# Far attention groups by pairs of heads, and 16x16 block inverses in two gathered sets, in a two-block transformer kernel

## The chip, the cores and the metric

The kernel runs on one core of one Trainium2 chip, as one program. The metric is the device time of one execution in microseconds (us): three executions of the kernel before took 3214.34, 3220.05 and 3222.51 us, so the median is 3220.05 us.

## The reference, cut to what matters

A sequence of 512 tokens of width 1024 goes through `first_block` (two layers of retention, forgetting attention and RWKV-7 side by side, then a feed-forward) and `second_block` (one layer of dilated window attention and a gated delta rule side by side, then a mixture of experts). Three pieces are touched by the change.

RWKV-7 is a recurrence over tokens, one state for each of 4 heads:

```python
sa = jnp.einsum('bhvk,bhk->bhv', state, a_t)
state = (state * w_t[:, :, None, :] + sa[..., None] * b_t[:, :, None, :]
         + v_t[..., None] * k_t[:, :, None, :])
```

The kernel computes it in chunks of 128 tokens: for each of 4 chunks x 4 heads, 16 in all, it needs the inverse of a 128x128 matrix, one plus a strictly triangular one.

The delta rule needs the same kind of inverse, for 8 heads in two halves of 4; the kernel takes chunks of 128 tokens here too, so each half has 16 matrices:

```python
a_mat = jnp.where(tril_strict, jnp.einsum('nbhid,nbhjd->nbhij', kbeta, kc) * decay_mat, 0.0)
t_mat = lax.linalg.triangular_solve(eye + a_mat, jnp.broadcast_to(eye, a_mat.shape),
                                    left_side=True, lower=True, unit_diagonal=True)
```

Window attention has three groups of 8 heads of 64 columns, with (window, dilation) of (128, 1), (512, 4) and (2048, 16). Query t sees t, t-d, ... back to t-window:

```python
scores = jnp.where(valid, scores, -jnp.inf)
m = jnp.max(scores, axis=-1, keepdims=True)
e = jnp.exp(scores - m)
denom = jnp.sum(e, axis=-1)
o = jnp.einsum('brhnqk,brhnkd->brhnqd', e, vb) / denom[..., None]
```

In groups 1 and 2 (the far ones) a tile of 128 queries needs a single tile of 128 keys; in group 0 it needs two.

## The kernel before, in words

TensorE runs one long stream of projections, called the flow: for every weight tile three matmuls (lines L370, L371, L372: head by head, rest by head, head by rest of numbers split in two), into PSUM banks 6 and 7 in turn. Weights come in pieces of up to 1024 columns; ScalarE makes each piece's head (`flow_head`, L389) and VectorE its rest (`flow_rest`, L400), and VectorE empties the banks (L1560 `sgf` in the first block, L1803 `pad` in the second, where the convolution of the delta rule follows on L1807, L1812, L1820, L1824). Everything else is side work, written in three functions a stage (`tensor_part`, `vector_part`, `scalar_part`), one for each engine. Between its steps such a function calls `flow.pe(at(x))`, `flow.dve(at(x))` or `flow.act(at(x))`, which puts the flow's own instructions of that engine up to the share x of the stage in the queue. So the order on each engine is fixed when the program is built, each queue runs in order, and one instruction that waits holds up everything behind it, the flow too.

The stages touched, each in the first block twice (layers 0 and 1) or in the second block's delta rule twice (halves 0 and 1):

- `rwkv_pairs` (L1038) makes with 8 groups of fp32 matmuls the matrices `g_all` (masked by VectorE, L1087, 16 times) and apart from them, with 4 short matmuls for each two heads (L1076), the lower-triangular operand `low`, kept by ScalarE (L1101).
- `delta_pairs` (L2302) makes 4 times, once for each head of the half, a 128x512 `low_t` (L2389) of 4 matrices.
- `base_inverse` (L1118) inverts the 16x16 blocks on the diagonal. ScalarE starts 8 DMAs out of `low` (L1135, each 16 rows x 16 matrices x 16 columns), one DMA brings all blocks back one to a lane of a 128x256 tile (L1138), VectorE solves all 128 at once in 15 steps of two instructions (L1167, L1169), one DMA takes them away (L1141), and 8 more put them back into the diagonal of `low` (L1145).
- `rwkv_inverse` (L1182) and `delta_inverse` (L2410) then build the whole inverses from the blocks, in two sets of 8 matrices and three levels, on TensorE (L1222 to L1250, L2449 to L2480), with copies on ScalarE and sums on VectorE. L1222 and L2449, the first transposes of a set, need the blocks back (L1267, L2497).
- `window_group` (L1975) does one attention group: for each of 8 heads logits (L2011, 4 matmuls), mask and top (L2071, L2075) on VectorE, exponentials (L2093) on ScalarE, the turn of the result (L2021), the values' turn (L2030, once for two heads), and the product with the values (L2041, 4 matmuls into one half of bank 4), which VectorE copies out for two heads together (L2085). L2144 opens the mixing of the three groups.

## Time and profile before

| | |
|---|---|
| median of three executions | 3220.05 us |
| the profiled execution's own time | 3221.36 us |
| its span, first to last instruction | 3219.5 us |
| mean granted TensorE clock | 0.956 |
| PE busy | 2927.7 us, 91% |
| VectorE (DVE) busy | 1704.0 us, 53% |
| ScalarE (ACT) busy | 1255.0 us, 39% |

Busy time is that in which an engine runs an instruction; what it lacks to the span is idle time, and a row of the timeline shows in square brackets how long the engine was idle before that instruction and which instruction's end it waited for. A timeline row gives the start in us from the span's start, the length in us (`x8` are eight instructions in a row together), the engine, the line of the source, and output <- inputs. A matmul's length is longer than the distance to the next one, as they overlap. PEld is the loading of weights, ACTq and SPq are DMAs being issued by ScalarE and SyncE. The granted clock of a stretch is a share of full speed.

### The profile page before, as it was taken

The numbers are of one execution on the slowest core, as the hardware profiler recorded it, in microseconds if no ns is written. First come the engines' busy times: TensorE is split into PE (matmuls) and PEld (weight loads), VectorE is DVE, ScalarE is ACT, GpSimd is POOL, SyncE is SP. The second block draws the span as 40 slices with busy tenths as digits, with TensorE's granted clock in tenths as the row PEclk, the third lists the DMA queues.
The fourth block names the chain that finished last, engine by engine and source line by source line (L and its number), as shares of the span: only waits on it lengthen the run. The fifth ranks groups of instructions, "written<-read, shape, count | busy, mean of one in ns | idle before, by whom it ended". The sixth has DMA issues, their size and how long they took to land.

```text
span 3219.5 us, 35407 instructions
## 1 busy us (share of the span) xinstructions
PE 2927.7 (91%) x13998; PEld 2307.8 (72%) x13998; DVE 1704.0 (53%) x2469; ACT 1255.0 (39%) x1913; POOL 14.8 (0%) x22
## 2 busy tenths in 40 slices
PE   6998899999999988999999999997779789969997
PEld 5566677888886666778888877765467677858886
DVE  3455535555334564355554334446575545449995
ACT  3233233333222342334332334453434424348883
POOL 0000000000000000000000000000000000000000
PEclk9998899999999989999999999998889889989998
DMA  4111112333331112122333321111111112359981
GB/s 160 46 40 62 41 38 95 99 95 96 95 126 60 43 50 56 33 89 92 98 98 112 98 92 53 60 52 41 33 40 34 36 37 79 100 197 357 400 334 59
DMA packets 96180, 307.70 MB, mean 96 GB/s; under 512 B 25744, under 2 KB 31760, under 8 KB 84240
## 3 DMA queue, kind: packets, MB, share of 16 engines
q1 hardware_dynamic: 69056, 284.88, 26.1%
q10 hardware_dynamic: 24368, 11.12, 1.2%
q0 software_dynamic: 2592, 9.44, 0.8%
q8 instruction: 112, 1.84, 0.2%
q14 instruction: 52, 0.43, 0.0%
HBM read 296.49 MB, written 8.91 MB: 95 GB/s over the span
## 4 chain that ended last, share of the span: by engine, by line
PE 78%; DVE 9%; ACT 5%; issue 4%; DMA 2%; ACTq 1%; POOL 0%; POOLq 0%; DVEq 0%
PE bank L370 19%; PE bank L372 18%; PE bank L371 18%; PE bank L365 2%; PE bank L367 2%; PE bank L366 2%; ACT flow_head L389 2%; DVE flow_rest L400 1%; PE bank L1929 1%; PE bank L2011 1%; DMA h_rows<-tokens 1%; PE bank L2041 1%; PE bank L2462 1%; PE bank L1232 1%; DVE dn L1812 1%
## 5 line engine op out<-in xcount | busy, mean ns | idle before, releaser
L400 DVE TENSOR_TENSOR flow_rest<-flow_raw,flow_head 128x1024 fp32r<-128x1024 f32 (+2 forms) x372 | 438.5, 1179 | 954.6 <-ACT flow_head L389 954.6
L370 PE MATMUL bank<-h_head,flow_head 128*128 128x512 f32 x2144 | 900.0, 420 | 28.8 <-DVE flow_rest L400 24.5
L371 PE MATMUL bank<-h_rest,flow_head 128*128 128x512 f32 x2144 | 847.3, 395 | 0.0
L372 PE MATMUL bank<-h_head,flow_rest 128*128 128x512 f32 x2144 | 846.9, 395 | 0.0
L389 ACT ACTIVATE flow_head<-flow_raw 128x1024 fp32r<-128x1024 f32 (+2 forms) x372 | 379.1, 1019 | 717.5 <-PE bank L372 669.4
L370 PEld LDWEIGHTS bank<-h_head,flow_head 128*128 128x128 f32 x2144 | 411.2, 192 | 150.8 <-issue 62.5
L371 PEld LDWEIGHTS bank<-h_rest,flow_head 128*128 128x128 f32 x2144 | 410.9, 192 | 92.1 <-issue 16.3
L372 PEld LDWEIGHTS bank<-h_head,flow_rest 128*128 128x128 f32 x2144 | 409.3, 191 | 89.1
L370 PE MATMUL bank<-ff_head,flow_head 128*128 128x512 f32 x352 | 136.9, 389 | 0.0
L371 PE MATMUL bank<-ff_rest,flow_head 128*128 128x512 f32 x352 | 136.9, 389 | 0.0
L372 PE MATMUL bank<-ff_head,flow_rest 128*128 128x512 f32 x352 | 136.9, 389 | 0.0
L400 DVE TENSOR_TENSOR flow_rest<-ring,flow_head 128x1024 fp32r<-128x1024 f32 x90 | 107.7, 1221 | 20.3 <-ACT flow_head L389 17.2
L400 DVE TENSOR_TENSOR late_rest<-ring,late_head 128x1024 fp32r<-128x1024 f32 x88 | 105.1, 1220 | 2.3 <-ACT late_head L389 0.4
L389 ACT ACTIVATE flow_head<-ring 128x1024 fp32r<-128x1024 f32 x90 | 94.7, 1061 | 21.5 <-PE bank L367 20.5
L389 ACT ACTIVATE late_head<-ring 128x1024 fp32r<-128x1024 f32 x88 | 93.3, 1062 | 19.5 <-PE bank L367 14.7
L370 PE MATMUL bank<-yh,flow_head 128*128 128x512 f32 x96 | 44.8, 467 | 43.5 <-DVE sgf L1560 43.5
L370 PE MATMUL bank<-mh,flow_head 128*128 128x512 f32 x192 | 77.1, 401 | 7.1 <-DVE mr L1591 5.5
L1658 ACT ACTIVATE ff_head<-ff_up 128x512 fp32r<-128x512 f32 x44 | 27.9, 633 | 138.1 <-DVE ff_up L1654 138.1
L2093 ACT ACTIVATE win_pr<-win_lg,minus_top 128x128 f32<-128x128 f32 (+1 forms) x96 | 40.8, 426 | 96.0 <-DVE minus_top L2075 96.0
L371 PEld LDWEIGHTS bank<-ff_rest,flow_head 128*128 128x128 f32 x352 | 66.1, 188 | 13.8
L372 PEld LDWEIGHTS bank<-ff_head,flow_rest 128*128 128x128 f32 x352 | 66.1, 188 | 13.7
L370 PEld LDWEIGHTS bank<-ff_head,flow_head 128*128 128x128 f32 x352 | 66.1, 188 | 13.6
(603 smaller groups left out, 4291.1 us busy)
## 6 DMA issues: line engine op xcount, KB each, us to landing
flow_raw<-in_w_in SPq DMA_DIRECT2D x176, 512.0 KB, 3.5
ring<-in_experts SPq DMA_DIRECT2D x84, 1024.0 KB, 7.2
flow_raw<-in_w_gate_up SPq DMA_DIRECT2D x88, 512.0 KB, 3.5
flow_raw<-in_w_down SPq DMA_DIRECT2D x32, 512.0 KB, 3.6
flow_raw<-in_w_out SPq DMA_DIRECT2D x24, 512.0 KB, 3.5
flow_raw<-in_paths SPq DMA_DIRECT2D x24, 256.0 KB, 2.7
flow_raw<-in_w_down SPq DMA_DIRECT2D x16, 384.0 KB, 3.1
flow_raw<-in_path_b SPq DMA_DIRECT2D x8, 512.0 KB, 3.5
```

The source lines that it names most:

```text
L365: nc.tensor.matmul(ps[bank][:, :], head, wh[:, c:c + S], start=start, stop=False)
L366: nc.tensor.matmul(ps[bank][:, :], head, wr[:, c:c + S], start=False, stop=False)
L367: last = nc.tensor.matmul(ps[bank][:, :], rest, wh[:, c:c + S], start=False, stop=stop)
L370: nc.tensor.matmul(ps[u.bank][:, :], wh[:, c:c + P], head, start=start, stop=False)
L371: nc.tensor.matmul(ps[u.bank][:, :], wh[:, c:c + P], rest, start=False, stop=False)
L372: last = nc.tensor.matmul(ps[u.bank][:, :], wr[:, c:c + P], head, start=False, stop=stop)
L389: nc.scalar.activation(self.parts_of[p.slot][0][:, 0:p.words], p.raw, ACT.Copy).then_inc(self.heads, 1)
L400: nc.vector.tensor_tensor(self.parts_of[p.slot][1][:, 0:p.words], p.raw, f32(self.parts_of[p.slot][0][:, 0:p.words]), ALU.subtract).then_i ...
L1232: last = nc.tensor.matmul(BX[c][:, m * P:m * P + n], CT[c][:, m, :], T[c][:, m, 0:n], start=True, stop=True)
L1812: ins = nc.vector.scalar_tensor_tensor(dst, k.pad[:, b, j:j + S], tap[:, j:j + 1], dst, ALU.mult, ALU.add)
L1929: nc.tensor.matmul(ps[j % 4][:, :], sums, sq[:, j % slots, :], start=True, stop=True).then_inc(*summed.up())
L2093: last = nc.scalar.activation(pr[:, u % 2, b * w * P:(b + 1) * w * P], lg[:, u % 2, b * w * P:(b + 1) * w * P], ACT.Exp, bias=k.minus_top[ ...
```

## The change

The separate product `low` is gone, with its copies. After every fourth matrix of `g_all` (or after each head's `low_t`) VectorE gathers the blocks itself: a product with the mask of the diagonal blocks and a reduction over the 8 block columns, to 128x64 (`base_take`). The 16 matrices go in two sets of 8, each with one DMA out, one in, one away and one back. Each set is solved on 64 lanes, so there are 30 solve instructions a set. Set 0 is sent and solved while the pairs are still being made; set 1 is sent once set 0's solve is over and solved between the levels of set 0's inverse. One function, `triangular_inverse`, serves both blocks.

```diff
-            for u, b, jn in two:
-                last = nc.tensor.matmul(ps[4 + u % 2][:, (h0 // 2) * P:(h0 // 2) * P + P], ar[b:b + HD, jn, 0, :],
-                                        bt[b:b + HD, jn, :], start=True, stop=True)
-            if h0 == 2:
-                last.then_inc(*lows.up())
             flow.pe(at(.2 + .8 * (u0 + 2) / 16))
 
     def vector_part():
         flow.dve(at(.1))
         mask = const["before_upto"].unsqueeze(1).to_broadcast([P, 2, 256])
+        base_clear(k, base)
         for u in range(16):
             v.wait_ge(*pairs.at(u + 1))
             nc.vector.tensor_tensor(g_all[:, u, :].rearrange("p (a n) -> p a n", a=2),
                                     ps[u % 4][:, :].rearrange("p (a n) -> p a n", a=2), mask, ALU.mult).then_inc(*masked.up())
+            if u % 4 == 3:
+                v.wait_ge(*masked.at(u + 1))
+                base_take(k, base, u // 4, g_all[:, u - 3:u + 1, 0:P], const["own_block"])
             flow.dve(at(.2 + .8 * (u + 1) / 16))
+            if u >= 12:
+                base_solve(k, base, 0, 4 * (u - 12), 4 * (u - 11))
...
-        for n in range(NT):
-            flow.act(at(.2 + .2 * (n + .9)))
-            a.wait_ge(*lows.at(n + 1))
-            for q in range(2):
-                last = nc.scalar.activation(low[:, 4 * n + q:4 * n + q + 3:2, :],
-                                            ps[4 + q][:, 0:256].rearrange("p (u t) -> p u t", u=2), ACT.Copy)
-            last.then_inc(*kept.up())
+        flow.act(at(.6))
+        base_out(k, base, 0, dram)
+        flow.act(at(.8))
+        base_in(k, base, 0, dram)
...
+def base_take(k, base, n, mats, own_block):
+    nc = k.nc
+    k.dve_chain(nc.vector.tensor_tensor(base.spread, mats, own_block.unsqueeze(1).to_broadcast([P, 4, P]), ALU.mult))
+    nc.vector.tensor_reduce(base.own[:, 4 * n:4 * n + 4, :], base.spread.rearrange("p u (b j) -> p u j b", j=BASE), AX.X,
+                            ALU.add).then_inc(*base.taken.up())
...
+def base_out(k, base, i, dram):
+    k.a.wait_ge(*base.taken.at(2 * i + 2))
+    k.a.dma_start(dram["blocks"][i].rearrange("u b i j -> (b i) u j"), base.own[:, 8 * i:8 * i + 8, :]).then_inc(
+        *base.blocks_left.up(16))
...
@@ in triangular_inverse: vector_part, then scalar_part
             for l in range(L0, LV - 1):
+                if i == 0:
+                    base_solve(k, base, 1, 8 * (l - L0), 8 * (l - L0 + 1))
...
+        flow.act(at(.1))
+        base_out(k, base, 1, dram)
+        base_away(k, base, 0, dram)
+        flow.act(at(.2))
+        base_in(k, base, 1, dram)
+        base_back(k, base, 0, dram)
...
@@ in window_group
+        def logit_two(c):
...
+            for b in range(4):
+                for h in range(2):
+                    r = slice(h * HD, (h + 1) * HD)
+                    last = nc.tensor.matmul(ps[h][:, b * P:(b + 1) * P], q[r, c, b * P:(b + 1) * P], kk[r, c, b * P:(b + 1) * P],
+                                            start=True, stop=True)
...
+            for c in range(5):
+                if c < 4:
+                    logit_two(c)
+                flow.pe(at((c + .5) / 5))
+                if c < 4:
+                    values(c)
+                if c:
+                    turn(2 * c - 2)
+                    turn(2 * c - 1)
+                flow.pe(at((c + 1) / 5))
+                if c:
+                    apply_two(c - 1)
...
@@ in delta_pairs: vector_part, in the loop over the heads and behind it
+            v.wait_ge(*lowered.at(h + 1))
+            base_take(k, base._replace(spread=dl[:, h % 2, :].rearrange("p (u t) -> p u t", u=4)), h, mine(k.low_t, h),
+                      const["own_block"])
+            if h == 2:
+                base_solve(k, base, 0, 0, 5)
+        base_solve(k, base, 0, 5, BASE)
```

How the order moves. ScalarE, RWKV layer 0, from the last copies of the pairs stage to the first copy of the inverse, before:

```order
L389 ACTIVATE flow_head<-flow_raw 128x512
L1101 ACTIVATE low<-bank 128x2x128 x2
L1565 ACTIVATE sgf<-sgf 128x512
L1101 ACTIVATE low<-bank 128x2x128 x4
L1135 DMA blocks<-low 16x16x16 x8
L389 ACTIVATE flow_head<-flow_raw 128x1024
L1138 DMA spare_lanes<-blocks 128x256
L1565 ACTIVATE sgf<-sgf 128x512
L389 ACTIVATE flow_head<-flow_raw 128x1024
L1141 DMA blocks_back<-spare_lanes 128x256
L1145 DMA low<-blocks_back 16x16x16 x8
L389 ACTIVATE flow_head<-flow_raw 128x512
```

And after (`base_own` holds the gathered blocks, `base_given` the lanes, `base_solved` their inverses):

```order
L390 ACTIVATE flow_head<-flow_raw 128x512
L1135 DMA blocks<-base_own 128x8x16
L1579 ACTIVATE sgf<-sgf 128x512
L1141 DMA base_given<-blocks 64x256
L390 ACTIVATE flow_head<-flow_raw 128x1024
L1135 DMA blocks<-base_own 128x8x16
L1147 DMA blocks_back<-base_solved 64x256
L1579 ACTIVATE sgf<-sgf 128x512
L390 ACTIVATE flow_head<-flow_raw 128x1024
L1141 DMA base_given<-blocks 64x256
L1153 DMA base_own<-blocks_back 128x8x16
L390 ACTIVATE flow_head<-flow_raw 128x512
```

The copies of `low` are gone, the first DMA out stands one head and one `sgf` earlier, and where 8 DMAs stood there are one or two; set 1's way out shares the queue with set 0's way back.

VectorE at the end of the same pairs stage, before:

```order
L1087 TENSOR_TENSOR g_all<-bank,table_b 128x512 x7
L1152 MEMSET spare_lanes 128x256
L1153 MEMSET spare_lanes 128x16
L400 TENSOR_TENSOR flow_rest<-flow_raw,flow_head 128x1024
L1560 TENSOR_TENSOR sgf<-bank,root 128x512
L1579 SCALAR_TENSOR_TENSOR sgf<-sgf,bank 128x512
L1583 TENSOR_TENSOR acc<-acc,sgf 128x512
L1167 TENSOR_TENSOR spare_lanes<-spare_lanes 128x15
```

And after:

```order
L1080 TENSOR_TENSOR g_all<-bank,table_b 128x512
L1128 TENSOR_TENSOR base_spread<-g_all,table_b 128x512
L1129 TENSOR_REDUCE base_own<-base_spread 128x64
L1173 TENSOR_TENSOR base_term<-base_given,base_solved 64x39
L1176 TENSOR_TENSOR base_solved<-base_solved,base_term 64x13x3
L1173 TENSOR_TENSOR base_term<-base_given,base_solved 64x28
L1176 TENSOR_TENSOR base_solved<-base_solved,base_term 64x14x2
L1173 TENSOR_TENSOR base_term<-base_given,base_solved 64x15
L1176 TENSOR_TENSOR base_solved<-base_solved,base_term 64x15
L401 TENSOR_TENSOR flow_rest<-flow_raw,flow_head 128x1024
L1574 TENSOR_TENSOR sgf<-bank,root 128x512
```

The split of the weights (L400, now L401) and the emptying of bank 7 (L1560, now L1574) stood ahead of the solve; now the last mask, the fourth gathering and the last steps of set 0's solve stand ahead of them.

VectorE in delta half 0, from the last `low_t` on, before (the solve starts right behind these rows):

```order
L2386 TENSOR_TENSOR ai_t<-bank,dl 128x4x128
L2389 TENSOR_TENSOR low_t<-bank,dl 128x4x128
L1812 SCALAR_TENSOR_TENSOR dn_1_186<-pad,pk_53,dn_1_186 128x512 x3
L1152 MEMSET spare_lanes_196 128x256
L1153 MEMSET spare_lanes_196 128x16
L1824 SCALAR_TENSOR_TENSOR dn_1_186<-sgf_179,dn_1_186 128x512
L400 TENSOR_TENSOR flow_rest<-flow_raw,flow_head 128x1024
L1803 TENSOR_TENSOR pad<-bank,root 128x512
```

And after, from the last three steps of the solve:

```order
L1173 TENSOR_TENSOR base_term_201<-base_given_199,base_solved_200 64x39
L1176 TENSOR_TENSOR base_solved_200<-base_solved_200,base_term_201 64x13x3
L1173 TENSOR_TENSOR base_term_201<-base_given_199,base_solved_200 64x28
L1176 TENSOR_TENSOR base_solved_200<-base_solved_200,base_term_201 64x14x2
L1173 TENSOR_TENSOR base_term_201<-base_given_199,base_solved_200 64x15
L1176 TENSOR_TENSOR base_solved_200<-base_solved_200,base_term_201 64x15
L1827 SCALAR_TENSOR_TENSOR dn_1_189<-pad,pk_53,dn_1_189 128x512 x3
L1839 SCALAR_TENSOR_TENSOR dn_1_189<-sgf_182,dn_1_189 128x512
L401 TENSOR_TENSOR flow_rest<-flow_raw,flow_head 128x1024
L1818 TENSOR_TENSOR pad<-bank,root 128x512
```

The three `pad` steps of the convolution, the split and the emptying of bank 7 stood ahead of the solve; now the whole solve of set 0 and four gatherings stand ahead of them.

TensorE in far group 2, with the numbers of the banks, before:

```order
L2021 MATMUL bank2<-base_table_52,win_pr_165 128x128 x4
L2041 MATMUL bank4<-win_pt_166,win_v_167 64x128 x4
L2030 MATMUL bank5<-base_table_52,win_2_2_163 128x128 x4
L370 MATMUL bank7<-h_head_50,flow_head_55 128x512
L371 MATMUL bank7<-h_rest_51,flow_head_55 128x512
L372 MATMUL bank7<-h_head_50,flow_rest_56 128x512
L370 MATMUL bank7<-h_head_50,flow_head_55 128x512
L371 MATMUL bank7<-h_rest_51,flow_head_55 128x512
L372 MATMUL bank7<-h_head_50,flow_rest_56 128x512
L2011 MATMUL bank0<-win_2_1_162,win_2_0_161 128x128 x4
```

And after:

```order
L373 MATMUL bank7<-h_head_50,flow_rest_56 128x512
L2081 MATMUL bank4<-win_pt_169,win_v_170 64x128 x8
L2069 MATMUL bank0<-win_2_1_165,win_2_0_164 128x128
L2069 MATMUL bank1<-win_2_1_165,win_2_0_164 128x128
L2069 MATMUL bank0<-win_2_1_165,win_2_0_164 128x128
L2069 MATMUL bank1<-win_2_1_165,win_2_0_164 128x128
L2069 MATMUL bank0<-win_2_1_165,win_2_0_164 128x128
L2069 MATMUL bank1<-win_2_1_165,win_2_0_164 128x128
```

Logits of one head went to one bank in a row; now two heads' logits alternate between bank 0 and bank 1, and one group of 8 matmuls (L2081) serves two heads with the values, where two groups of 4 stood.

## Rows read from the trace of the kernel before

**Rows 1.** The page: the chain that ended last, by engine.

```profile
PE 78%; DVE 9%; ACT 5%; issue 4%; DMA 2%; ACTq 1%; POOL 0%; POOLq 0%; DVEq 0%
```

**Rows 2.** Stretches: length, then each engine's busy time, granted clock, DMA share, GB/s.

```profile
318.00:344.00 26.00, 24.46 (x158) 18.39 (x159) 14.12 (x22) 7.18 (x15) 0.00 (x0) 1.00 0.16 52
2152.00:2192.00 40.00, 39.76 (x213) 31.33 (x214) 23.73 (x33) 23.20 (x68) 0.00 (x0) 0.96 0.13 40
2192.00:2222.00 30.00, 22.70 (x115) 17.07 (x114) 18.85 (x24) 12.16 (x31) 0.00 (x0) 0.89 0.17 53
2344.00:2386.00 42.00, 41.67 (x256) 37.54 (x257) 33.64 (x62) 11.60 (x17) 0.00 (x0) 0.95 0.15 42
2524.00:2567.00 43.00, 37.94 (x240) 34.35 (x241) 27.63 (x52) 13.25 (x18) 0.00 (x0) 0.92 0.15 40
```

**Rows 3.** Timeline of PE, RWKV stages: start, length, engine, line, operation, [idle before, releaser].

```profile
351.92 0.80 PE L370 MATMUL bank<-yh,flow_head 128*128 128x512 f32 x1 [4.38 <-DVE sgf L1560]
...
368.45 2.32 PE L1222 MATMUL bank<-base_table,bt 128*128 128x128 f32 x8 [8.02 <-DVE bt L1267]
...
393.27 2.32 PE L1222 MATMUL bank<-base_table,bt 128*128 128x128 f32 x8 [3.04 <-DVE bt L1267]
...
1275.07 1.11 PE L1222 MATMUL bank<-base_table,bt 128*128 128x128 f32 x4 [7.54 <-DVE bt L1267]
```

**Rows 4.** Timeline of VectorE and ScalarE, RWKV layer 0, through the inverse of 16x16 blocks.

```profile
343.69 1.29 DVE L1087 TENSOR_TENSOR g_all<-bank,table_b 128x512 f32<-128x512 f32 x2 [0.89 <-PE bank L1066]
...
350.04 1.23 DVE L400 TENSOR_TENSOR flow_rest<-flow_raw,flow_head 128x1024 fp32r<-128x1024 f32 x1 [4.51 <-ACT flow_head L389]
...
353.10 0.17 DVE L1167 TENSOR_TENSOR spare_lanes<-spare_lanes 128x15 f32<-128x15 f32 x1
...
360.13 0.18 DVE L1169 TENSOR_TENSOR spare_lanes<-spare_lanes 128x15 f32<-128x15 f32 x1
...
362.07 3.83 ACTq L1145 DMA_DIRECT2D low<-blocks_back  x8
```

**Rows 5.** The tile blocks_back: shortest, median and longest landing.

```profile
DMA to landing us min/median/max: 1.6/2.1/3.7
```

**Rows 6.** Groups by line, 1900:2220: a VectorE reduction over 128x512.

```profile
L2075 DVE TENSOR_REDUCE minus_top<-win_lg 128x4 f32<-128x512 f32 x16 | 11.0, 688 | 0.5
```

**Rows 7.** Timeline of PE: four kinds of small matmuls and what starts behind them.

```profile
331.91 0.39 PE L1076 MATMUL bank<-bt,ar 64*128 64x128 f32 x4
332.23 0.50 PE L370 MATMUL bank<-h_head,flow_head 128*128 128x512 f32 x1
...
2158.54 1.16 PE L2011 MATMUL bank<-win,win 64*128 64x128 f32 x8
2159.62 0.50 PE L370 MATMUL bank<-h_head,flow_head 128*128 128x512 f32 x1
...
2166.57 1.09 PE L2041 MATMUL bank<-win_pt,win_v 128*64 128x128 f32 x8
...
208.15 1.09 PE L704 MATMUL bank<-fox_pt,v_tok 128*64 128x128 f32 x16
```

**Rows 8.** Timeline of PE, the last far attention group: its waits.

```profile
2194.47 1.71 PE L2041 MATMUL bank<-win_pt,win_v 128*64 128x128 f32 x8 [2.14 <-DVE win L2085]
...
2209.13 1.06 PE L2041 MATMUL bank<-win_pt,win_v 128*64 128x128 f32 x8 [1.87 <-DVE win L2085]
...
2219.69 2.72 PE L2144 MATMUL bank<-base_table,minus_top 128*8 128x128 f32 x12 [3.29 <-DVE win L2085]
```

**Rows 9.** Timeline, delta halves: VectorE ahead of the first inverse, then PE in both halves.

```profile
2379.76 0.68 DVE L2389 TENSOR_TENSOR low_t<-bank,dl 128x512 f32<-128x512 f32 x1
...
2388.99 0.58 PE L370 MATMUL bank<-h_head,flow_head 128*128 128x512 f32 x1 [2.01 <-DVE pad L1803]
...
2406.20 2.32 PE L2449 MATMUL bank<-base_table,inv_tt 128*128 128x128 f32 x8 [12.63 <-DVE inv_tt L2497]
...
2585.19 2.32 PE L2449 MATMUL bank<-base_table,inv_tt 128*128 128x128 f32 x8 [12.98 <-DVE inv_tt L2497]
```

More of the change, by code:

```diff
@@ L13 @@
 import numpy as np
+from collections import namedtuple
 from contextlib import ExitStack, contextmanager
@@ L2044, in apply @@
             last.then_inc(*applied.up())
[L2046 to L2056 removed]
+        def logit_two(c):
+            if c == 0:
+                pe.wait_ge(*k.qk_done.at(8))
+            else:
+                pe.wait_ge(*masked.at(2 * c))
+            for b in range(4):
[3 more added lines that the diff above has]
+                                            start=True, stop=True)
+                    if b == 3:
+                        last.then_inc(*logits.up())
```

383 lines of the change are left out of this document (145 added, 238 removed).

## The prediction

> **What bounds the kernel now.** I read the chain of waits first: TensorE holds 78% of it [rows 1], so a microsecond counts only if TensorE works less or waits less. So I went to TensorE's timeline for its waits, and looked in the stretches [rows 2] at how much room the engines beside it have there. Three kinds of place are touched.
>
> In RWKV layer 0 TensorE waits 4.38 us at 351.92 for bank 7, which VectorE empties only after its split, and that waits for a head behind 8 DMAs at the head of ScalarE's queue; then 8.02 us at 368.45 for the inverted blocks, and 3.04 at 393.27 between the sets [rows 3]. Layer 1 has the same pattern (7.54 us at 1275.07). In the delta halves it waits 12.63 and 12.98 us for the blocks [rows 9]. In far group 2 it waits 2.14, 1.87 and 3.29 us for VectorE's copy of a result [rows 8], which in a single queue stands behind split, mask and convolution.
>
> **Passes of small matmuls.** An fp32 matmul is two passes in the trace. Four passes of L1076, heads in alternate halves of the contraction rows, take 332.23 - 331.91 = 0.32 us, 0.08 each; eight passes of L2011, all in one half, take 2159.62 - 2158.54 = 1.08 us, 0.135 each, with the same 128 columns [rows 7]. So alternate row halves overlap. For the product with the values, L2041 needs 1.09 us for 8 passes into one column half, and L704 1.09 us for 16 in alternate halves [rows 7]. The change makes both pairs alternate. The Trainium skill ("TensorEngine Tiling (Array Packing)", Theoretical Speedup) gives up to 2x where a dimension is at most 64; the rows show 1.7x and 2x. Its Gotcha 1 says that row tiles can't use one PSUM bank together; the logits go to two banks, but the values' product goes to one, in column halves, and L704 shows that this overlaps; by the page's rule read for columns too, the values would keep their old cost and the sum would be 6 us less.
>
> **Far group 1.** Logits: 8 x 1.08 = 8.6 become 4 x 16 x 0.08 = 5.1 us, -3.5. Values: 8 x 1.02 (1.09 less the overlap with the next) = 8.2 become 3 x 1.03, since the last of the four now stands behind the last flow of the stage, in the shadow of a wait on ScalarE for the next norm: -5.1. No wait lies in this stage. Sum -8.6. Bounds: 0, if nothing overlaps, and -10.
>
> **Far group 2.** The same -8.6 of TensorE work; the waits of 2.14 and 1.87 go, since there are half as many meetings and each copy has a fifth of the stage instead of a tenth; and the slow clock behind them goes: the granted clock of this stretch is 0.89 against 0.96 ahead of it [rows 2], about 0.7 us. That is -13.2. But VectorE's 24 + 15 us of work [rows 2] must now fit in 51 us instead of 64, in the same queue order as the splits. I take -13; bounds -17 (the 3.29 goes too) and -4 (VectorE holds up TensorE in each of the five steps).
>
> **RWKV inverses.** Removed: 8 x 0.32 us of TensorE in the pairs stage, -2.6 us [rows 7]; 8 ScalarE copies; 8 + 8 DMAs of which each row names 3.8 us at the head of ScalarE's queue for 8 [rows 4]. Added on VectorE: 4 gatherings, each a product and a reduction of 128x512; a reduction of that size is 688 ns [rows 6] and a product half of the 1.29 us of two [rows 4], so 1.3 to 1.5 with the wait between, 5.8 us; and another solve. A solve took 353.10 to 360.31 = 7.2 us for 30 instructions [rows 4] on 128 lanes; their length goes with the elements of a lane, so on 64 lanes I take the same 7.2 for each set.
>
> VectorE has 26 - 14.1 = 11.9 us free in the pairs stage [rows 2] but gets all four solve pieces behind the 13th mask. From there: the 13th mask ends near 340.5 (the pairs run 2 us ahead by then), three pieces of 1.8 to 2.1 us and three masks of 0.6 to 348.4, the gathering to 349.9, the last three steps to 351.1, then the split 1.2 and the emptying 0.6. Bank 7 is free at about 353.5, 1.6 later than before: the first wait grows from 4.4 to about 8.5, as TensorE comes 2.6 earlier. It costs nothing if the blocks are back by the time that TensorE has run its 30 flow matmuls, 7 to 9 us: away at 351.2, landed 353.3, back issued behind a head at 358.0, landed 360.5, first product of the inverse at 361.6, behind a split. So the first transposes start at about 362.9 instead of 368.45: -5.5. The solve of set 1 lies between the levels, 4 us on VectorE ahead of the sum of the first level: +0.9 of new waits, but ScalarE no longer issues 8 DMAs and set 1 has the same work: I take -5.9 at 393.27. Layer 1 the same: -12 for both. Bounds per layer: -9 (nothing of the bank 7 wait is left) and 0 (a landing 1.6 us later in each of four transfers).
>
> A landing of 16 KB takes 1.6, in the median 2.1, at most 3.7 us [rows 5]. The new transfer has 1024 rows of 64 bytes, 64 KB, as four of the old ones. I take 2.5.
>
> The Trainium skill ("DMA: Bandwidth & Descriptors", Specifications) wants rows of at least 512 bytes for full rate and calls shorter ones read-modify-write; the change keeps 64-byte rows and puts them in one DMA. No row of one such DMA of 64 KB exists here; if its landing grew four times with its rows, the sum below would lose what rival B says.
>
> **Delta half 0.** VectorE is busy 33.6 of 42 us in the pairs stage, against 27.6 of 43 in half 1 [rows 2]. Behind the last `low_t` at 2379.76 [rows 9] it had three convolution steps, a split and the emptying of bank 7, with idle time between, and TensorE went on at 2388.99. Now: three gatherings and five solve steps ahead push that `low_t` to about 2386, the fourth gathering to 2387.6, ten steps of the solve 4.9 to 2392.5, the convolution 2.9, the split 1.1 and the emptying: 2397.5 to 2398.5, +9 to +9.5. Behind it stand 36 flow matmuls in place of 12 in front of the transposes, so the wait of 12.63 shrinks to almost nothing: transposes at about 2408.5 instead of 2406.2, +2.3, and behind them set 1's transfers and solve steps, which find VectorE busy with the convolution: +3.2 more. Sum +5.5; bounds 0 and +12.
>
> **Delta half 1.** The same edit with 9 us more room: the bank 7 wait is about 8 us, but the transposes start at about 2581.5 instead of 2585.19 [rows 9]. -3.4; bounds -7 and +3.
>
> **Sum.** -8.6 - 13.0 - 12.0 + 5.5 - 3.4 = -31.5. The profiled execution took 3221.4, so 3189.9; the median of the runs is 1.3 lower. I say 3190.
>
> **Rivals.**
> (A) VectorE becomes the bound. Each stage of the change packs more or the same VectorE work in less time, and where a queue is full each wait moves on to the emptying of a bank. For it: 0.79 busy in far group 2 afterwards, 0.80 in delta half 0 before. Against: VectorE idle for 15.4 of the 43 us before the inverse of half 1 and for 11.9 of the 26 in RWKV's pairs stage [rows 2]. Then far group 2 gives -7, the RWKV layers -4 each, delta half 0 costs 8, half 1 gives 1: -8.6 - 7 - 8 + 8 - 1 = -16.6: 3205.
> (B, slower) The 64 KB transfers land late. Four of them stand in a row before a set's first transposes, set 0's way back and set 1's way out share ScalarE's queue, and a head of the flow stands behind each wait. The gain of the inverses and windows, 31.5 us, over 4 x 4 transfers is 2.0 us each: with landings of 4.5 us instead of 2.5 the change is worth nothing, with 5.5, if none is hidden, 16 x 3.0 - 31.5 = +16.5: 3238. For it: 3.7 us has been seen when 8 small ones ran together; against: that was their last one, with as many rows.
> (C) The pairs of matmuls don't overlap, since two fp32 passes of one matmul stand next to each other: passes cost 0.135 and 0.1275 as before and logits give 3.5 back a group and six heads' values 6.1 - 3.1 = 3.0: +13 on the sum, 3203. Against: [rows 7] are fp32 as well.
> (D) The emptying of bank 7 isn't late, because ScalarE and VectorE have less to wait for than I counted: the growth of the first wait (4 us a layer) and delta's +5.5 vanish: 3176.
>
> **How the numbers follow.** Forecast (3182 to 3197) 0.46; A (3198 to 3212) 0.22; C 0.08; D 0.14; B 0.06; the rest 0.04 on the slow side. The measurement tells 0.3%, 9.7 us, from no change: faster is below 3210.4. That holds for the forecast, D, C and four fifths of A: 0.86; within 0.3%: 0.08; slower 0.06. The range takes the forecast, D, C and most of A: 3174 to 3208.
>
> **What would show it.** In the changed profile: logits of two heads in 1.3 us and the product with the values in 1.03; no wait over 1 us inside far group 2; first transposes of RWKV at a wait near 0, with 8 to 9 us at bank 7 just before; a delta half 0 that is longer than before and a half 1 that is shorter; landings of the 64 KB transfers between 2 and 3 us. I am wrong if these landings are over 4 us, if far group 2 stays over 57 us, or if the bank 7 wait of an RWKV layer is over 11 us.

## The result, and the profile after

The changed kernel takes 3207.72 us in the median of 11 runs (3199.31 to 3219.59), the kernel before 3219.79 us (3214.34 to 3234.20, 11 runs): a ratio of 0.9960, 95% interval 0.9944 to 0.9976. The interval leaves out 1: it is faster by about 13 us, where 30 were forecast. The median lies in the forecast's range of 3174 to 3208, by 0.3 us, at the end that was there for rival A. The profiled execution took 3209.15 us against 3221.36.

The page of the changed kernel: busy time by engine, and the chain that ended last [rows 1].

```profile
PE 2914.3 (91%) x13934; PEld 2296.8 (72%) x13934; DVE 1752.0 (55%) x2621; ACT 1247.3 (39%) x1897; POOL 14.8 (0%) x22
...
PE 75%; DVE 12%; ACT 5%; issue 5%; DMA 2%; ACTq 0%; POOL 0%; POOLq 0%; DVEq 0%
```

TensorE's share of the chain fell from 78% to 75% and VectorE's rose from 9% to 12%: the new gatherings and solve steps stand partly on the path.

TensorE in the RWKV layers, timeline of the changed kernel (start, length, engine, line, operation, idle before and releaser), the answer to [rows 3]:

```profile
351.68 0.80 PE L371 MATMUL bank<-yh,flow_head 128*128 128x512 f32 x1 [8.58 <-DVE sgf L1574]
352.28 0.63 PE L372 MATMUL bank<-yr,flow_head 128*128 128x512 f32 x1
352.70 0.63 PE L373 MATMUL bank<-yh,flow_rest 128*128 128x512 f32 x1
...
356.76 0.40 PE L371 MATMUL bank<-h_head,flow_head 128*128 128x512 f32 x1
357.00 0.40 PE L372 MATMUL bank<-h_rest,flow_head 128*128 128x512 f32 x1
...
367.09 2.00 PE L1244 MATMUL bank<-kt,spare_a 128*128 128x64 f32 x16 [0.62 <-ACT kt L1304]
...
385.55 2.32 PE L1218 MATMUL bank<-base_table,spare_a 128*128 128x128 f32 x8 [3.90 <-DVE spare_a L1267]
...
1260.58 0.80 PE L371 MATMUL bank<-yh,flow_head 128*128 128x512 f32 x1 [8.58 <-DVE sgf L1574]
...
1275.99 2.00 PE L1244 MATMUL bank<-kt,spare_a 128*128 128x64 f32 x16 [1.11 <-ACT kt L1304]
...
1296.01 2.32 PE L1218 MATMUL bank<-base_table,spare_a 128*128 128x128 f32 x8 [3.87 <-DVE spare_a L1267]
```

The wait for bank 7 is 8.58 us (forecast 8.5) in both layers, and the first transposes have none. Read the starts of the plain rows, not their lengths: behind the long wait the matmuls follow each other every 0.42 us, and from 356.5 on every 0.24. That is TensorE's granted clock, 1.2 and then 2.4 GHz.

VectorE just ahead of that wait's end: fourth gathering, last solve step, split, emptying of bank 7.

```profile
347.00 0.69 DVE L1128 TENSOR_TENSOR base_spread<-g_all,table_b 128x512 f32<-128x512 f32 x1
347.73 1.00 DVE L1129 TENSOR_REDUCE base_own<-base_spread 128x64 f32<-128x512 f32 x1
...
349.73 0.18 DVE L1176 TENSOR_TENSOR base_solved<-base_solved,base_term 64x15 f32<-64x15 f32 x1
349.82 1.21 DVE L401 TENSOR_TENSOR flow_rest<-flow_raw,flow_head 128x1024 fp32r<-128x1024 f32 x1
350.96 0.67 DVE L1574 TENSOR_TENSOR sgf<-bank,root 128x512 f32<-128x512 f32 x1
```

A gathering takes 1.7 us, not 1.3 to 1.5: its reduction is 1.00 us, where the one of [rows 6] over as many elements is 0.69. That one reads neighbours; this one reads every 16th value, 64 bytes apart. The Trainium skill ("SBUF — State Buffer", the note on cachelines) says that a read that goes to another 16-byte line each time pays a penalty, so that fp32 can be strided freely only up to 4 values; the two rows agree, at 1.45 times.

Those two rows differ in one more thing, 64 results a lane against 4, so how much of the 1.45 is the stride isn't told apart.

The last far group, TensorE, which answers to [rows 7] and [rows 8]:

```profile
2158.54 1.09 PE L2081 MATMUL bank<-win_pt,win_v 128*64 128x128 f32 x16
2159.57 1.16 PE L2069 MATMUL bank<-win,win 64*128 64x128 f32 x16
...
2190.43 1.09 PE L2081 MATMUL bank<-win_pt,win_v 128*64 128x128 f32 x16 [1.75 <-ACT win_pt L2161]
...
2197.41 2.72 PE L2214 MATMUL bank<-base_table,minus_top 128*8 128x128 f32 x12 [5.88 <-DVE win L2140]
```

And VectorE ahead of the last wait:

```profile
2193.97 2.33 DVE L1827 SCALAR_TENSOR_TENSOR dn<-pad,pk,dn 128x512 f32<-128x512 f32 x3 [0.79 <-ACT dn L1822]
2196.21 1.05 DVE L2140 COPY win<-bank 128x512 f32<-128x512 f32 x1
```

Sixteen passes now take the time of eight, for the logits and for the product with the values: 2159.57 - 2158.54 = 1.03 us, as forecast. But the last copy of the stage stands behind three steps of the convolution, and TensorE waits 5.88 us for it, where it waited 3.29.

The delta halves: first VectorE's load in the pairs stage of half 0 (length, then busy time of PE, PEld, DVE, ACT, POOL, granted clock, DMA share, GB/s), the answer to [rows 2].

```profile
2321.00:2368.00 47.00, 42.65 (x256) 37.42 (x257) 40.73 (x81) 11.47 (x18) 0.00 (x0) 0.95 0.12 37
```

Then TensorE's waits in both halves, the answer to [rows 9]:

```profile
2353.85 1.16 PE L2415 MATMUL bank<-dn,dn 128*128 128x128 f32 x8 [2.11 <-DVE ai_t L2458]
...
2358.96 1.16 PE L2429 MATMUL bank<-kb,dn 128*128 128x128 f32 x8 [0.98 <-DVE kb L2442]
...
2377.42 0.79 PE L371 MATMUL bank<-h_head,flow_head 128*128 128x512 f32 x1 [8.44 <-DVE pad L1818]
...
2387.74 2.32 PE L1218 MATMUL bank<-base_table,inv_tt 128*128 128x128 f32 x8 [5.82 <-DVE inv_tt L1267]
...
2413.89 0.66 PE L1218 MATMUL bank<-base_table,inv_tt 128*128 128x128 f32 x4 [1.60 <-DVE inv_tt L1267]
...
2556.51 0.80 PE L371 MATMUL bank<-attn_head,flow_head 128*128 128x512 f32 x1 [7.76 <-DVE sgf L1857]
...
2574.24 2.87 PE L1244 MATMUL bank<-inv_x,inv_tt 128*128 128x64 f32 x16 [1.54 <-ACT inv_x L1304]
...
2595.91 2.32 PE L1218 MATMUL bank<-base_table,inv_tt 128*128 128x128 f32 x8 [3.88 <-DVE inv_tt L1267]
```

In half 0 VectorE is nearly full (40.7 of 47 us), and TensorE waits for it in the pairs stage already, 2.11 and 0.98 us, before it meets bank 7 and the inverse.

The landings of the 64 KB transfers, shortest, median and longest: first the two kinds with 1024 rows of 64 bytes (a set's gathered blocks on their way out of `base_own`, and its inverses on their way back in), then the way in to `base_given`, which has 64 rows of 1 KB.

```profile
DMA to landing us min/median/max: 2.1/2.3/3.8
...
DMA to landing us min/median/max: 2.0/2.8/3.5
```

The second trace of the changed kernel has one landing of 4.2 us among its 32, the way back of set 0 in RWKV layer 0, and its first transposes don't wait for it either. Rival B needed 4.5 us in all of them: it is out.

**Where the time went.** The same matmul of the weight flow can be found in every trace; the time from one to another is a stretch that can be compared. Averages over the traces of all kernels here that share that part unedited (4 to 12 traces each; us; "low" is how much of it TensorE spent at 1.2 GHz):

| stretch | before (low) | changed (low) | difference | forecast |
|---|---|---|---|---|
| far group 1 | 102.3 (6.8) | 89.6 (3.5) | -12.7 | -8.6 |
| far group 2 | 93.1 (21) | 82.7 (21) | -10.4 | -13.0 |
| RWKV layer 0, pairs and inverse | 123.6 (19) | 121.3 (22) | -2.3 | -6 |
| RWKV layer 1, pairs and inverse | 105.2 (17) | 102.0 (20) | -3.2 | -6 |
| the 123 us behind layer 1's inverse | 123.5 (7) | 126.2 (14) | +2.7 | 0 |
| delta half 0 | 155.3 (23) | 163.2 (24) | +7.9 | +5.5 |
| delta half 1 | 147.9 (28) | 147.1 (31) | -0.8 | -3.4 |
| sum | | | -18.8 | -31.5 |

Layer 0's stretch has two lengths in either kind of kernel (122.4 or 124.8 us with the old inverse, 120.8 to 121.2 or 122.5 with the new one), so -2.3 is a mean over both. The timed ratio says -13. The other 6 us must lie in stretches that the change doesn't touch, or in executions that weren't traced, and the experiments look for them too.

### The profile page after: what moved, and what is told of

Its sections match the earlier page's. It is cut to its first block, busy times and chain, and to the rows that moved or that the text cites. A ratio compares the mean times of both kernels' runs of the same rounds, so it can differ in the third digit from the quotient of the medians.

```text
span 3207.3 us, 35374 instructions
## 1 busy us (share of the span) xinstructions
PE 2914.3 (91%) x13934; PEld 2296.8 (72%) x13934; DVE 1752.0 (55%) x2621; ACT 1247.3 (39%) x1897; POOL 14.8 (0%) x22
## 4 chain that ended last, share of the span: by engine, by line
PE 75%; DVE 12%; ACT 5%; issue 5%; DMA 2%; ACTq 0%; POOL 0%; POOLq 0%; DVEq 0%
PE bank L371 19%; PE bank L372 18%; PE bank L373 18%; PE bank L366 2%; PE bank L368 2%; PE bank L367 2%; ACT flow_head L390 2%; DVE flow_rest L401 2%; PE bank L1231 1%; PE bank L1944 1%; DVE dn L1827 1%; DMA h_rows<-tokens 1%; PE bank L1244 1%; DVE base_term L1173 1%; DVE base_solved L1176 1%
## 5 line engine op out<-in xcount | busy, mean ns | idle before, releaser
L401 DVE TENSOR_TENSOR flow_rest<-flow_raw,flow_head 128x1024 fp32r<-128x1024 f32 (+2 forms) x372 | 438.5, 1179 | 946.1 <-ACT flow_head L390 946.0
L401 DVE TENSOR_TENSOR flow_rest<-ring,flow_head 128x1024 fp32r<-128x1024 f32 x90 | 107.7, 1221 | 22.9 <-ACT flow_head L390 19.7
L401 DVE TENSOR_TENSOR late_rest<-ring,late_head 128x1024 fp32r<-128x1024 f32 x88 | 105.1, 1219 | 2.3 <-ACT late_head L390 0.4
L372 PE MATMUL bank<-mr,flow_head 128*128 128x512 f32 x192 | 76.7, 400 | 0.0
L373 PE MATMUL bank<-mh,flow_rest 128*128 128x512 f32 x192 | 76.4, 398 | 0.0
```

What stands on the lines that cost most here:

```text
L372: nc.tensor.matmul(ps[u.bank][:, :], wh[:, c:c + P], rest, start=False, stop=False)
L373: last = nc.tensor.matmul(ps[u.bank][:, :], wr[:, c:c + P], head, start=False, stop=stop)
L401: nc.vector.tensor_tensor(self.parts_of[p.slot][1][:, 0:p.words], p.raw, f32(self.parts_of[p.slot][0][:, 0:p.words]), ALU.subtract).then_i ...
```

## The experiments

Each was timed beside the kernel before, and the ratio is to it, unless a single time is given.

**The changed kernel once more.**

> The changed kernel, run again. In the two traces at hand the touched stages differ by -21 us and the stretches that the change does not touch by +9 us, all of it where the granted clock is low for longer. Theory L (local): those 9 us are chance; here the untouched stretches (984 to 1074, 1294 to 1448 and 2816 to 2905 of the flow) have other low-clock times than in the first trace, and the ratio is 0.9935 (-21 us). Theory G (given back): the change shifts where the clock falls; the same stretches have the same +9 us against before, and the ratio is 0.996 (-13 us).

0.9963 (0.9949 to 0.9977), 3205.99 us. The result repeats, and the number is theory G's. Its mechanism holds in part only: in this trace, of an execution of 3198.18 us, the stretch from 984 to 1074 takes 90.6 us and the one from 2816 to 2905 takes 89.4, as in the kernel before (90.6 and 89.2; 94.5 and 92.4 in the first trace of the changed one). Of the three stretches that the theory names only the one behind RWKV layer 1 is long again.

**The far groups alone.** The kernel before with `window_group` of the changed one.

> The kernel before with the far attention groups by pairs of heads, the inverses as before. Theory L: -10.7 us in group 1 and -10.3 in group 2 as in the changed kernel, so 3199 us, ratio 0.9935. Theory G: part of it comes back as low clock, ratio 0.996 or more. My sum of the prediction had -21.6.

0.9959 (0.9945 to 0.9974), 3205.95 us: as much as the whole change.

**The inverses alone.** The changed kernel with `window_group` of the kernel before.

> The changed kernel with the far attention groups as before, so the inverses alone. Theory L: RWKV -5.3 and -2.7 us as in the first trace of the changed kernel, delta halves +7.3 and 0: within 0.1% of before, ratio 1.000. By the sum of the prediction it is -9.9 us, ratio 0.997. Theory G: slower than before, ratio 1.002.

1.0021 (1.0006 to 1.0036): the inverses by themselves make the kernel slower, by some 7 us.

**The delta halves as before.** The changed kernel with the delta halves' own inverse back.

```diff
-        base = delta_pairs(k, hf, dram, part(t0, t1, .12, .35))
-        corner = triangular_inverse(k, base, mats, (k.inv_t, k.inv_x, k.inv_tt, k.inv_ct), k.const_2, dram, part(t0, t1, .35, .75))
+        lowered = delta_pairs(k, hf, part(t0, t1, .12, .35))
+        corner = delta_inverse(k, lowered, dram, part(t0, t1, .35, .75))
```

> The changed kernel with the delta rule's pairs and inverse as before (RWKV inverses and far groups changed). Theory L: the delta halves cost +7.2 us in the changed kernel, so this is 7 us faster than it: ratio 0.9915 if untouched stretches are chance, 3192 to 3200 us. Theory G: 0.994 to 0.996. The prediction had +2.1 for both halves together, which would make it as fast as the changed kernel.

0.9944 (0.9930 to 0.9959), 3200.59 us: the new delta halves cost about 6 us, as their stretches say (+7.9 - 0.8).

**The far groups alone again, and the kernel before once more**, for more traces.

> The kernel with only the far groups by pairs, once more. In its first trace the stretch behind the groups (2236 to 2343 of before) took 111.4 us with 70 us at the low clock, in every other trace 102.4 with 40. All five of its timed runs had a low mean clock (0.950 to 0.952). Theory G (the change shifts where the clock falls): the 111 us come back, and the ratio stays near 0.996. Theory L (chance of one run): 102.4 us, clock 0.956, ratio 0.993.

> The kernel before, for a second trace. Theory L: its untouched stretches vary as much as those of the five other traces (272 to 277 us up to 300, 100 to 104 from 975 to 1075, 88.6 to 91.8 in the experts' stretch). Theory G: they repeat the first trace (275.9, 100.1, 88.6), and the stretch behind the second RWKV inverse (1327 to 1450) takes 123.5 as in the two traces whose RWKV inverse is as before, against 125.4 to 126.5 in the four with the new one.

0.9956 (0.9940 to 0.9972), 3202.75 us; and 3220.21 us. By their stretches the far groups are worth 23 us, timed three times (below) only 13 to 14.

**Bank 7 emptied earlier in RWKV.** The delta halves as before; set 0's last 8 solve steps stand behind the split and the emptying of bank 7, and set 0's way back ahead of a head of the flow.

```diff
-            if u >= 12:
+            if u in (12, 13):
                 base_solve(k, base, 0, 4 * (u - 12), 4 * (u - 11))
+        flow.dve(at(1.3))
+        base_solve(k, base, 0, 8, BASE)
...
         base_away(k, base, 0, dram)
+        base_back(k, base, 0, dram)
         flow.act(at(.2))
         base_in(k, base, 1, dram)
-        base_back(k, base, 0, dram)
```

> The kernel with the delta rule as before, and in the RWKV layers the last 8 of set 0's 15 solve steps behind the split and the emptying of bank 7 instead of ahead of them, and its way back ahead of the next head on ScalarE. If VectorE's order is what makes the wait of 8.6 us at bank 7, it falls to about 5.5 and the first transposes come 3 us earlier in each layer: 6 us less than the kernel with delta as before, ratio 0.9925. If the time of a set's trip to the lanes decides instead, the wait only moves behind the flow's 30 matmuls, and the ratio stays at 0.9944.

0.9928 (0.9913 to 0.9943), 3194.17 us. That is 6 us better than the kernel with the delta halves as before, but the two intervals overlap (0.9930 to 0.9959). TensorE in that kernel:

```profile
348.21 0.79 PE L371 MATMUL bank<-yh,flow_head 128*128 128x512 f32 x1 [5.64 <-DVE sgf L1576]
351.92 0.79 PE L371 MATMUL bank<-h_head,flow_head 128*128 128x512 f32 x1 [0.79 <-DVE sgf L1595]
...
386.33 2.32 PE L1220 MATMUL bank<-base_table,spare_a 128*128 128x128 f32 x8 [5.20 <-DVE spare_a L1269]
```

The wait for bank 7 is 5.64 + 0.79 us instead of 8.58, and layer 0's stretch 118.6 us instead of 121.3: there the 8.58 us were not free. In layer 1 the wait shrinks as much and the stretch doesn't, 101.2 us where five traces with the late emptying have 101.3 to 103.0, and the stretch behind it stays long. So the traces show some 3 of the 6 us.

**And the last copy of a far group earlier**: the last product with the values stands 1/25 of the stage further forward, and its copy a third of a step.

```diff
-                flow.pe(at((c + 1) / 5))
+                flow.pe(at((c + (1 if c < 4 else .8)) / 5))
...
-                flow.dve(at((u + .9) / (U + 2)))
+                flow.dve(at((u + (.9 if near or u < 9 else .6)) / (U + 2)))
```

> The same with the last product with the values and the last copy of a far group 1/25 of the stage earlier, ahead of the last three convolution steps on VectorE. If the copy's place in VectorE's queue makes the wait of 5.9 us before the mixing, that wait falls by 2.2 to 4 us (ratio 0.0007 to 0.0012 below the kernel beside it); if it is the exponentials and turns on ScalarE that come last, nothing changes.

0.9918 (0.9898 to 0.9938), 3193.07 us. The last wait, 5.88 us, is gone, the one of 1.75 us ahead of it is 3.08, and the two stretches shrink by 3.7 and 1.9 us; but the ratio can't be told from the one before.

**Idle transposes ahead of RWKV's waits.** 28 transposes of the identity, unread, ahead of the wait at bank 7, and 12 ahead of set 1's transposes; nothing else is changed.

```diff
+def fill(k, const, bank, n):
+    for m in range(n):
+        k.nc.tensor.transpose(k.ps[bank][:, 0:P], const["ident"], const["ident"])
...
+            flow.pe(at(0.1))
+            fill(k, const, 4, 28)
         for i in range(SETS):
             flow.pe(then(i, 0))
+            if i and tokens:
+                fill(k, const, 2, 12)
```

> The changed kernel with idle work for TensorE in the RWKV inverses: 28 transposes of the identity into a free bank ahead of the wait at bank 7 (8.6 us) and 12 ahead of set 1's first transposes (3.9 us), in both layers; their results aren't read, so the computation is the same. Theory G: what the inverses give back is low clock after the longer wait; the low clock of 319 to 450 and of 1226 to 1450 falls by some 10 us in each, the stretches 396 to 450 and 1327 to 1450 go back to their lengths before, and the kernel is 5 to 8 us faster than the changed one, ratio 0.994. Theory V: the time is lost to VectorE's and ScalarE's chains between the levels; then the low clock goes but the times of these stretches stay within 1 us, ratio 0.996.

> The kernel before with the same idle work ahead of its three waits in the RWKV inverses (14, 26 and 9 transposes for waits of 4.4, 8.0 and 3.0 us), results not read. Theory G: it gains about as much as the changed kernel does or less, since its waits are followed by less low clock: -2 to -6 us, ratio 0.9985. Theory V: nothing, 1.000.

The changed kernel with them: 0.9932 (0.9918 to 0.9947), 3201.95 us, against 0.9960 and 0.9963 without. The kernel before with 14, 26 and 9 of them at its own waits: 0.9999 (0.9989 to 1.0008). The stretch behind layer 1's inverse, where nothing is edited, is the same 622 matmuls in every kernel. Its windows, each from the same weight matmul to the same other one (columns as above), of the kernel before and of the changed one:

```profile
1327.10:1450.09 122.99, 115.13 (x622) 90.09 (x621) 57.21 (x82) 40.53 (x60) 0.00 (x0) 0.97 0.22 69
```

```profile
1324.40:1449.86 125.46, 117.60 (x622) 92.01 (x621) 57.21 (x82) 40.53 (x60) 0.00 (x0) 0.94 0.21 68
```

Of the changed one with transposes, of the one with bank 7 emptied earlier, and of the next kernel below, which has both:

```profile
1314.47:1437.85 123.38, 115.52 (x622) 90.34 (x621) 57.20 (x82) 40.52 (x60) 0.00 (x0) 0.96 0.20 69
```

```profile
1314.36:1440.53 126.17, 118.28 (x622) 92.56 (x621) 57.19 (x82) 40.53 (x60) 0.00 (x0) 0.94 0.20 67
```

```profile
1319.95:1445.52 125.57, 117.71 (x622) 92.14 (x621) 57.21 (x82) 40.52 (x60) 0.00 (x0) 0.95 0.20 68
```

TensorE's waits in all five are the same four, 7.9 us together, yet the changed kernel needs 2.5 us more: its granted clock is 0.94 instead of 0.97. With 28 and 12 transposes the clock is 0.96 and the stretch 123.4 us long. So part of RWKV's gain is given back as slow clock. What sets it off isn't shown: a shorter wait at bank 7 leaves this stretch at 126.2 us, and with 20 and 16 transposes it is at 125.6, so the cure of the 28 and 12 rests on one trace. That idle transposes are no gift by themselves, the kernel before shows: its time at 1.2 GHz in both layers fell (17 or 20 to 10, and 17 to 14 us) and its time did not.

**All of it.** Earlier emptying, earlier copy, delta halves as before, and idle transposes at RWKV (20 and 16), ahead of the mixing weights (30) and of the delta blocks (36).

> The fastest variant so far (delta as before, RWKV solve behind the split, last copy earlier) with idle transposes ahead of the RWKV waits, of the wait for the mixing weights (9.4 us) and of both waits of 12.5 us for the delta rule's blocks. Theory G: the low clock falls by 50 to 80 us of its 297 and the time by 15 to 30 us: 3165 to 3178, ratio 0.985 to 0.989. Theory V: no change beyond 3 us, 0.991.

0.9904 (0.9890 to 0.9918), 3191.21 us: faster than both kernels, and the lowest median here, though not to be told from 0.9918. Theory G had 3165 to 3178 us for it and missed by far. Its trace has 243 us at the low clock where the kernel with the early emptying alone has 279, and is 4 us shorter, with the earlier copy besides: the low clock that these transposes take away was hardly a loss of time. In the RWKV layers they brought nothing here, 121.0 and 102.0 us against 118.6 and 101.2.

**The RWKV inverses alone.** The delta halves and the far groups as before.

> The kernel before with the two-set inverse in its two RWKV layers alone: far groups and delta halves are those of before. It holds the largest miss of the forecast by itself. The forecast's term (-12 us) gives a ratio of 0.9963. What the stretches of the traces gave (-2.1 us in layer 0, -3.1 in layer 1, +2.5 in the scan behind it, so -2.7) gives 0.9992. The timed kernels by difference (inverses alone 1.0021, all as changed but delta 0.9944 against 0.9963) give 1.0002. If the low clock that the changed kernels have on average comes with the RWKV inverse, the result is nearer 1.000 than 0.9992 and the mean granted clock is below the 0.956 of before; if it comes with the far groups, the clock stays at 0.956 and the ratio is 0.9992 or less.

1.0004 (0.9994 to 1.0014), 3224.59 us. The term that was forecast as -12 us is worth nothing (-1.9 to +4.5 us). The stretches of all kernels with this inverse, at -2.8, are a little kinder; what may take that away stands under "Outside the changed stages" below.

**What the far groups lose.** Two traces of one kernel, the far groups alone. From its first run, a stretch of the mixing of the three results (columns as above):

```profile
2240.00:2270.00 30.00, 26.99 (x53) 14.93 (x53) 19.11 (x28) 5.61 (x9) 0.00 (x0) 0.50 0.05 17
```

and the wait of TensorE's that follows it:

```profile
2273.28 0.61 PE L2287 MATMUL bank<-h_head,w_beta_head 128*16 128x512 f32 x1 [6.29 <-DVE w_beta_rest L2305]
```

From its second run, the same stretch and the same wait:

```profile
2240.00:2270.00 30.00, 17.83 (x62) 8.69 (x61) 17.40 (x30) 5.95 (x10) 0.00 (x0) 0.77 0.10 36
```

```profile
2258.43 0.61 PE L2287 MATMUL bank<-h_head,w_beta_head 128*16 128x512 f32 x1 [12.14 <-DVE w_beta_rest L2305]
```

In the first, TensorE comes out of its 10 us wait for the mixing weights and stays at 1.2 GHz for this whole window; the mixing part takes 111.4 us, 70 of them at the low clock. In the second it takes 101.8 us, 40 of them low. The profiled runs took 3210.51 and 3197.64 us. The second is where the stretches put the far groups (-23). The long form stands in 5 of 11 traces with the changed far groups and in none of 5 with the old ones.

The Trainium skill ("TensorE: Matmul & The Clock Gate", Part 1) says that how many matmuls run slow at a kernel's start differs between runs of one kernel; the traces here show such a difference in mid-kernel, 70 against 40 us. Its advice there, to count the ramp as under 1% of a kernel's span, fits this wait in size (9 us are 0.3%), but the whole change brings 13.

To see whether this takes the far groups' missing 9 us: 30 idle transposes in that very wait, beside a third run without.

```diff
         pe.wait_ge(*picked.at(1))
+        pe.wait_ge(*kept.at(6))
+        fill(k, const, 4, 30)
         pe.wait_ge(*weights.at(1))
```

> The kernel before with the changed far groups, plus 30 idle transposes of the identity just ahead of the mixing weights, where TensorE waits 10 us for VectorE behind the far groups; nobody reads their results. Theory M: the far groups are worth 22.6 us by the sum of their stretches, but timed only 13 to 14 us, because in most runs TensorE's clock, down at 1.2 GHz behind the far groups' last copy, stays down for 30 us more in the mixing of the three results (one trace: 111.4 us for that part with 70 us at the low clock, another 101.8 with 40). The transposes stand in the wait itself and keep TensorE busy, so the clock is back earlier: ratio 0.9930 to 0.9945, run clocks at 0.956 or above, mixing part 102 to 103 us. Rival N: the missing 8 us have nothing to do with that wait (they come with the runs, or from stretches elsewhere): ratio 0.9955 as without the transposes, or worse if 30 transposes end later than the wait, and run clocks at 0.952.

> The changed far groups alone once more, as the companion of the run with idle transposes at the mixing weights, on the same chip. All theories: 0.9955 to 0.9960. Theory M says also that its runs split by their mean granted clock: those at 0.951 to 0.953 near 3203 to 3208 us and any at 0.955 or above near 3196; rival N expects no such split.

With transposes 0.9935 (0.9921 to 0.9948), 3201.94 us; without, 0.9958 (0.9945 to 0.9970), 3208.52 us. The time is the one that M named. But its trace is not: that run, of 3205.2 us span, still shows the long form, the mixing part at 111.4 us:

```profile
2220.00:2250.00 30.00, 30.00 (x59) 16.41 (x58) 19.49 (x28) 5.64 (x9) 0.00 (x0) 0.50 0.10 35
```

Two of its six runs had a mean clock of 0.956 and 0.958, with spans of 3194.9 and 3190.7 us, the other four 0.952 to 0.954 with 3200 to 3205; without transposes all six were at 0.950 to 0.954. So the transposes seem to make the slow form rarer, and don't prevent it. It is shown that the form costs 9 to 10 us where it happens, and that it happens with the changed far groups; that its frequency makes up the whole of the missing 9 us is argued only. Both traces of the changed kernel itself have the short form, 102.4 and 102.0 us.

## Why the prediction was wrong in size and right in sign

**Passes of small matmuls: right.** 16 passes took 1.03 and 1.16 us. They don't get in each other's way (rival C is out), and the values' product overlaps into one bank.

**Far group 1: more than forecast**, -12.7 for -8.6. The logits took 1.16 us for two heads, where four times four passes at 0.08 had made 1.28; the wait for the next norm behind the stage shrank from 3.69 to 2.67 us; and 3.3 us less at the low clock are worth half of that. The sum for this stage had counted matmuls only.

**Far group 2: -10.4 for -13.** The step that failed is "the waits of 2.14 and 1.87 go". They became 1.75 and two of 0.67 and 0.25, and the last grew from 3.29 to 5.88; "no wait over 1 us inside far group 2" did not come true. Half as many meetings also means that the last one has a whole step of VectorE's queue ahead of it, and moving the last product and its copy forward took that wait away. The term for the clock, 0.7 us, was nothing: 21 us at the low clock before and after.

**RWKV: the failed term, about -3 for -12**, and timed alone nothing. The wait at bank 7 is as forecast, 8.58 us for 8.5, and the first transposes have none, in both layers. Counted in the first traces from a weight matmul ahead of the stage, they start 4.7 and 4.9 us earlier than before (forecast 5.5), set 1's 4.9 and 3.7 (forecast 5.9); at the end of the stretches 3.8 and 1.9 are left, and 2.3 and 3.2 in the mean of all traces. Set 1's wait is 3.90 for 3.04 before, the +0.9 of the forecast.

Two things failed. A wait of 0.62 to 1.68 us stands at L1244 that I hadn't seen. And I took a wait as time only. Counted by waits and removed matmuls, layer 0 gains 2.6 + 2.3 = 4.9 us (20.28 us of waits became 17.94), layer 1 2.6 + 1.6, together 9.1; the stretches show 2.3 and 3.2, and 2.7 are lost again behind layer 1. Two waits of 4.4 and 8 us had become a single one of 8.6, and the time at 1.2 GHz rose by 3 us in each layer and by 7 behind the second. At half the clock these 13 us are worth up to 6.5, an estimate that leaves 2.6 of the 9.1, near the 2.8 that the stretches leave.

"It costs nothing if the blocks are back" was the wrong sentence: in layer 0 the earlier emptying shortened that wait, with the blocks back in time in both kernels, and brought 2.7 us. That the joining of the waits is what lowers the clock fits the two layers, but it is not shown, and behind layer 1 a shorter wait did not raise it. The idle transposes, which leave the wait, brought 9 us by the ratio and some 5 by the stretches in the changed kernel, and nothing in the kernel before.

**Delta half 0: +7.9 for +5.5, and half 1: -0.8 for -3.4.** The sign of both was right. In half 0 the waits rose from 23.9 to 29.3 us, which is the forecast's 5.5 almost exactly, but in part elsewhere than it said: bank 7 at 8.44, the transposes at 5.82 (I had said almost nothing), and 2.11 + 0.98 in the pairs stage, which I had given full room. A gathering of 1.75 us for 1.4, four times in a stage with 8 us of room, is one cause; the other 2.5 us of the stretch are not placed. In half 1 the waits fell by 3.1 us (25.5 to 22.4), as forecast, and 3 us more stood at the low clock; the rest of the difference is not placed. The forecast gave half 1 9 us more room than half 0; by [rows 2] it is 7 (15.4 against 8.4).

**The rivals.** A (VectorE becomes the bound, 3205) comes closest in the number. Its mechanism holds in delta half 0, where VectorE is full, and in part of far group 2; it doesn't explain RWKV, where VectorE had room. Its 0.79 busy in far group 2 is 0.76 by its own 24 + 15 us in 51. B and C are excluded by the landings (medians of 2.3 and 2.8 us) and the passes. D is excluded: bank 7 is late in each of the four places (8.58, 8.58, 8.44 and 7.76 us).

**Outside the changed stages.** The sum had no term for them. Two parts were seen besides the table's. One is the mixing part's long form. The other is the 89 us of the flow at the experts' router, where nothing is edited: 88.6 to 89.4 us in the three traces that have the old code in all changed stages, 92.4 in the first trace of the changed kernel. ScalarE waits there for a transfer to land, in the kernel before and in the changed one:

```profile
2869.45 0.60 ACT L2783 ACTIVATE tokens<-bank 128x512 f32<-128x512 f32 x1 [7.91 <-DMA h_rows<-tokens]
```

```profile
2856.56 0.60 ACT L2733 ACTIVATE tokens<-bank 128x512 f32<-128x512 f32 x1 [10.17 <-DMA h_rows<-tokens]
```

These are 2.3 of the 3.2 us, and they are no slow clock. The wait is near 8 us in ten traces and near 10 in six. All six have the new RWKV inverse; three more with it, the changed kernel's second trace among them, have 8. Why the landing is late is open, but it is about what RWKV's stretches gain.

The changed kernels' runs have a mean granted clock of 0.952, those of the kernel before 0.956. Over the runs of ten changed kernels, each set about its own mean, 0.001 of clock goes with 1.8 us of span, so 0.004 go with the missing 6 or 7. That is a correlation: it doesn't say where in the program the clock is lost, nor that nothing else is. The first 300 us vary from 272 to 277 in kernels of either kind, which no edit here explains.

## What to carry over

A sum of waits isn't a sum of time when TensorE's clock changes with them: in RWKV, waits and removed matmuls came to 9 us and the stretches to 3, with 13 us more at 1.2 GHz between them. An earlier release of the bank brought some of it back in one layer of two, and idle matmuls ahead of the wait in the changed kernel, but not in the kernel before. Before a stage is made denser, look at which engine has room in it: the same edit cost 8 us where VectorE was busy for 34 of 42 us, and nothing where it was busy for 28 of 43. Time the parts of a change apart: here one of three parts held the whole gain, and one took half of it away.

## What the runs showed of the hardware

- A VectorE reduction that reads every 16th fp32 value takes 1.00 to 1.05 us over 128x512, to 64 results a lane; one that reads neighbours, to 4 results, takes 0.69.
- Solve instructions on 64 lanes take 0.15 to 0.22 us for 15 to 64 elements of a lane, 30 of them 6.9 us (2.2 for the first five steps and 4.7 for the other ten in delta half 0); on 128 lanes it was 7.2 [rows 4].
- A 64 KB transfer with 1024 rows of 64 bytes lands in 2.3 us in the median (2.1 to 3.8); a 16 KB one took 2.1 [rows 5]. With 64 rows of 1 KB, on the way in, it was 2.8 (2.0 to 3.5).
- Two heads' fp32 passes, in alternate row halves or in alternate column halves of one bank, take the time of one head's: 1.16 and 1.03 us.
- One kernel's mixing part takes 101.8 or 111.4 us from run to run, with 40 or 70 us of it at 1.2 GHz behind a 10 us wait.
- ScalarE's wait for one landing of `h_rows<-tokens` among the experts' weights is near 8 or near 10 us from trace to trace.
